# Mixer of a two-layer diffusion block: group averages asked for later and used inside the next tile's taps

### What does this kernel compute?

```python
m_lat = jnp.split(c_lat @ ada_w[i] + ada_b[i], 6, axis=-1)   # both layers; c_con likewise
...
u = h @ w_in                                     # 512 tokens x 1024 -> 1536
a_val, a_gate, f = jnp.split(u, [512, 1024], axis=-1)
a = conv31(a_val * sigmoid(a_gate)) + conv_b     # 31 taps along the sequence, one filter per channel
ag = a.reshape(..., 8, 64)                       # groups of 64 channels
mu, var = mean(ag), mean((ag - mu) ** 2)
an = (ag - mu) * rsqrt(var + EPS)
a = silu(an * ln_g + ln_b)
fr = fft2(f in 4 groups of 128, over sequence and channels).real
y = concat([a, fr]) @ w_out                      # 1024 -> 1024
x = x + m_lat[2] * rms_norm(y, g)
```

### What does the change do?

1. **Later requests.** PE does `mean(j)` after chunks 4, 7, 10 and `var(j)` after chunks 5, 8, 11, instead of after 3, 5, 7, 9 and 4, 6, 8, 10; three tiles instead of four are served among the chunks.
2. **Used inside the next tile's taps.** DVE runs `centre(j-1)` ahead of tap 10 of tile `j`, and `norm(j-1)` ahead of tap 22. `sq` and `sd` get other buffers for the later tiles (`sg`).
3. **The last tile beside the Fourier product.** `mean(3)` comes after the second and `var(3)` after the fourth group of the sequence transform; the channel transform waits for three tiles only. ACT's `silu(2)` comes amid the copies of the channel transform, `square(3)`, `std(3)` and `silu(3)` around those of the sequence transform.
4. **Conditioning parts.** Chunks 0 and 1 use none, so all later parts are used four places later; ACT's `raw(g)` stands at fixed places, the last one behind the last token tile. From part 34 (`LATE`) there are five slots, three of them in the region of `w_in`, so SP waits for all 12 chunks ahead of part 36.

```diff
-    return i % SLOTS if i < WIDE else SLOTS - 2 + i % 2
+    if i < WIDE:
+        return i % SLOTS
+    return SLOTS - 2 + (i % 2 if i < LATE else (i - LATE) % 5)
...
+        def sq(j):
+            return sg[:, 1, :] if j == CJ - 1 else P1[:].rearrange("p a b c -> p (a b c)")[:, (j % 2) * 512:(j % 2 + 1) * 512]
+        def sd(j):
+            return sg[:, 0, :] if j >= CJ - 2 else P1[:].rearrange("p a b c -> p (a b c)")[:, 1024 + (j % 2) * 512:1024 + (j % 2 + 1) * 512]
...
                 for i in range(KC, NPARTS):
+                    if i == LATE + 2:
+                        sp.wait_ge(u_done, CJ * 3)
                     ada_load(sp, m, io, i)
...
-                        if k % 4 == 3:
+                        if k % 4 == 3 and n >= 2:
                             ada(1)
...
-                    if n >= 3:
-                        if n == 3:
-                            pe.wait_ge(params_done, 1)
-                        if (n - 3) % 2 == 0 and n < 11:
-                            mean((n - 3) // 2)
-                        elif n < 11:
-                            var((n - 4) // 2)
+                    if n in (4, 7, 10):
+                        mean((n - 4) // 3)
+                    if n in (5, 8, 11):
+                        var((n - 5) // 3)
                 pe.wait_ge(f_done, 4)
-                pe.wait_ge(centred, CJ)
-                pe.wait_ge(std_done, CJ)
+                pe.wait_ge(centred, CJ - 1)
+                pe.wait_ge(std_done, CJ - 1)
...
                     mm.then_inc(seq_done, 1)
                     ada(1)
+                    if g == 1:
+                        mean(CJ - 1)
+                    if g == 3:
+                        var(CJ - 1)
...
+                    if n in (4, 7, 10):
+                        square((n - 4) // 3)
+                    if n in (5, 8, 11):
+                        std((n - 5) // 3)
+                    if n in (6, 9):
+                        silu((n - 6) // 3)
+                    if n == 5:
+                        raw(1)
+                    if n == 9:
+                        raw(2)
...
                     act.activation(P1[:, n // 2, 2 * (n % 2):2 * (n % 2) + 2, :], ...).then_inc(ch_out, 1)
-                    if n % 4 == 3:
-                        raw(1)
+                    if n == 3:
+                        silu(2)
...
                     act.activation(mixT[:, 4 + g, :], m.ps[:, g, :], ACT.Copy).then_inc(seq_out, 1)
-                    raw(1)
+                    if g == 1:
+                        raw(3)
+                        square(3)
+                std(3)
+                silu(3)
...
                     if t:
                         x_square(t - 1)
+                raw(5)
                 x_square(TT - 1)
...
                     for w in range(1, CONV_W):
+                        if w in between:
+                            between[w](j - 1)
...
                 for j in range(CJ):
-                    conv(j)
-                    if j:
-                        norm(j - 1)
-                    centre(j)
+                    conv(j, {10: centre, 22: norm} if j else {})
+                centre(CJ - 1)
                 norm(CJ - 1)
```

More of the change, by code:

```diff
@@ L39 @@
 SLOTS = 6
-WIDE = 26
+WIDE, LATE = 26, 34
 class Memory:
@@ L84, in modulation_buffers @@
     m.row = sb("ada_row", [P, 2, 512])
-    m.part_in = [m.sem(f"ada_part_in{i}") for i in range(SLOTS)]
+    m.part_in = [m.sem(f"ada_part_in{i}") for i in range(SLOTS + 3)]
     m.part_used = m.sem("ada_part_used")
@@ L109, in part_tile @@
 def part_tile(m, i):
-    at = part_slot(i) * 2 * D
-    return m.W[:, 0:2, :].rearrange("p a b -> p (a b)")[:, at:at + 2 * D]
+    slot = part_slot(i)
+    at = (slot if slot < SLOTS else slot + 2) * 2 * D
+    return m.W[:].rearrange("p a b -> p (a b)")[:, at:at + 2 * D]
 def ada_load(sp, m, io, i):
@@ L445, in mixer @@
         rstd4 = sb("rstd4", [P, TT])
-        sq = P1[:].rearrange("p a b c -> p (a b c)")[:, 0:1024].rearrange("p (j n) -> p j n", j=2)
-        sd = P1[:].rearrange("p a b c -> p (a b c)")[:, 1024:2048].rearrange("p (j n) -> p j n", j=2)
+        def sq(j):
+            return sg[:, 1, :] if j == CJ - 1 else P1[:].rearrange("p a b c -> p (a b c)")[:, (j % 2) * 512:(j % 2 + 1) * 512]
+        def sd(j):
+            return sg[:, 0, :] if j >= CJ - 2 else P1[:].rearrange("p a b c -> p (a b c)")[:, 1024 + (j % 2) * 512:1024 + (j % 2 + 1) * 512]
         junk = P1[:].rearrange("p a b c -> p (a b c)")[:, 2048:3072]
@@ L540, in var @@
                     pe.wait_ge(squared, j + 1)
-                    pe.matmul(m.ps[:, 6, :], gmean[:], sq[:, j % 2, :], start=True, stop=True).then_inc(var_done, 1)
+                    pe.matmul(m.ps[:, 6, :], gmean[:], sq(j), start=True, stop=True).then_inc(var_done, 1)
                 order = [x for j in range(CJ) for x in (CJ + j, j)] + [2 * CJ + g for g in range(4)]
@@ L564, in _ @@
                         mm.then_inc(params_turned, 1)
-                    if n >= 3:
-                        if n == 3:
-                            pe.wait_ge(params_done, 1)
-                        if (n - 3) % 2 == 0 and n < 11:
-                            mean((n - 3) // 2)
-                        elif n < 11:
-                            var((n - 4) // 2)
+                    if n == 5:
+                        pe.wait_ge(params_done, 1)
+                    if n in (4, 7, 10):
+                        mean((n - 4) // 3)
+                    if n in (5, 8, 11):
+                        var((n - 5) // 3)
                 pe.wait_ge(f_done, 4)
-                pe.wait_ge(centred, CJ)
-                pe.wait_ge(std_done, CJ)
+                pe.wait_ge(centred, CJ - 1)
+                pe.wait_ge(std_done, CJ - 1)
                 for n in range(2 * TT):
@@ L615, in std @@
                     act.wait_ge(var_done, j + 1)
-                    if j >= 2:
-                        act.wait_ge(normed, j - 1)
-                    act.activation(sd[:, j % 2, :], m.ps[:, 6, :], ACT.Sqrt, bias=m.eps[:]).then_inc(std_done, 1)
+                    if j == CJ - 1:
+                        act.wait_ge(normed, j)
+                    act.activation(sd(j), m.ps[:, 6, :], ACT.Sqrt, bias=m.eps[:]).then_inc(std_done, 1)
                 def silu(j):
@@ L627, in square @@
                         act.wait_ge(var_done, j - 1)
-                    act.activation(sq[:, j % 2, :], mixT[:, j, :], ACT.Square).then_inc(squared, 1)
+                    act.activation(sq(j), mixT[:, j, :], ACT.Square).then_inc(squared, 1)
                 def x_square(t):
@@ L635, in x_square @@
                     act.activation(xjunk, m.X[:, t, :], ACT.Square, accum_out=m.ssq[:, t:t + 1]).then_inc(x_sq, 1)
-                part = [KC]
                 def params(g):
@@ L647, in params, with raw @@
                                 act.dma_start(m.grow[32 * j:32 * j + 2, g % 2, :], io["norm_g"][layer, n, (j % 2) * 512:(j % 2 + 1) * 512].partition_broadcast(2)).then_inc(params_in[g % 2], 16)
[L649 to L659, removed]
+                def raw(g):
+                    act.wait_ge(m.part_used, (g + 1) * KC)
+                    if g >= 3:
+                        act.wait_ge(published[g - 2], 64)
+                    act.activation(m.row[:, g % 2, :], m.ps[:, (5, 7)[g % 2], :], ACT.Identity, bias=m.one[:, g:g + 1]).then_inc(raw_out, 1)
+                    if g + 2 < NG:
+                        params(g + 2)
                 def f_copy(g):
@@ L677, in _ @@
                         act.activation(sg[:, j % 2, :], m.ps[:, n % 4, :], ACT.Sigmoid).then_inc(gate_done, 1)
-                    raw(1)
[L679 to L685, removed]
+                    if n in (4, 7, 10):
[4 more added lines that the diff above has]
+                        silu((n - 6) // 3)
+                    if n == 5:
+                        raw(1)
+                    if n == 9:
+                        raw(2)
+                act.wait_ge(published[1], 64)
+                for i in range(2):
+                    act.dma_start(G[:, i, :], m.MOD[0, i, 2, :].partition_broadcast(P)).then_inc(gate_in, 16)
                 for n in range(2 * TT):
@@ L688, in _ @@
                     act.activation(P1[:, n // 2, 2 * (n % 2):2 * (n % 2) + 2, :], m.ps[:, 4 + 2 * (n % 2), :].rearrange("p (g c) -> p g c", g=2), ACT.Copy).then_inc(ch_out, 1)
-                    if n % 4 == 3:
[L690 to L693, removed]
+                    if n == 3:
+                        silu(2)
+                act.wait_ge(published[2], 64)
+                norm_rows_load(act, m, 0, 1, 2, m.rows_in)
                 for g in range(4):
@@ L696, in _ @@
                     act.activation(mixT[:, 4 + g, :], m.ps[:, g, :], ACT.Copy).then_inc(seq_out, 1)
-                    raw(1)
-                act.wait_ge(published[2], 64)
-                norm_rows_load(act, m, 0, 1, 2, m.rows_in)
+                    if g == 1:
[3 more added lines that the diff above has]
+                silu(3)
```

(17 more changed lines are left out.)

### What does the profiler show before the change?

One profiled execution on the slowest core, in us unless ns is written; L12 is line 12 of the kernel. 1 busy time (PEld: TensorE's weight loads), 2 busy tenths in 40 slices (PEclk: granted clock), 3 DMA queues, 4 the chain that ended last, 5 costly groups with the idle time before them and its releaser, 6 DMA issues. The chain is left out here.

```text
span 2000.2 us, 27311 instructions
## 1 busy us (share of the span) xinstructions
PE 1488.5 (74%) x7058; PEld 713.3 (36%) x7059; DVE 900.2 (45%) x1848; ACT 418.6 (21%) x839; POOL 362.6 (18%) x598
## 2 busy tenths in 40 slices
PE   5887896768898776787811999875877777777770
PEld 1222433333344333333301654533433333333330
DVE  1597014355564433545328120823644444444434
ACT  3012212112111221212212001721222222122221
POOL 0100010422222222222100000003322222222210
PEclk7898997879999988888965999987988988899895
DMA  9734655469999999999646511006999999999954
GB/s 349 301 126 167 215 188 197 175 234 374 381 384 371 393 379 382 350 367 389 265 163 253 182 62 44 1 27 264 376 390 398 406 389 380 371 390 390 367 226 161
DMA packets 124133, 561.56 MB, mean 281 GB/s; under 512 B 19601, under 2 KB 20897, under 8 KB 84655
## 3 DMA queue, kind: packets, MB, share of 16 engines
q1 hardware_dynamic: 103030, 519.57, 68.1%
q0 software_dynamic: 19200, 37.90, 5.8%
q10 hardware_dynamic: 1848, 3.43, 0.5%
HBM read 545.52 MB, written 32.10 MB: 289 GB/s over the span
## 5 line engine op out<-in xcount | busy, mean ns | idle before, releaser
L1394 PE MATMUL ps<-W,moe1e_xT 128*64 128x256 f32 x1984 | 276.8, 427 | 132.2 <-issue 110.7
L1394 PE MATMUL ps<-W,moe0e_xT 128*64 128x256 f32 x1632 | 227.9, 428 | 106.4 <-issue 97.3
L1474 DVE STREAM_TRANSPOSE moe0e_xT<-moe_xg 32x256 f32<-32x256 f32 x616 | 268.1, 435 | 83.3 <-issue 75.6
L1474 DVE STREAM_TRANSPOSE moe1e_xT<-moe_xg 32x256 f32<-32x256 f32 x528 | 229.7, 435 | 74.5 <-issue 50.1
L1394 PEld LDWEIGHTS ps<-W,moe1e_xT 128*64 128x64 f32 x1984 | 149.8, 152 | 261.5 <-issue 217.4
L1394 PEld LDWEIGHTS ps<-W,moe0e_xT 128*64 128x64 f32 x1632 | 123.8, 153 | 212.3 <-issue 176.9
L1492 DVE TENSOR_TENSOR moe0e_hf<-moe0e_sl,ps 128x256 f32<-128x256 f32 x64 | 26.9, 421 | 240.5 <-ACT moe0e_sl L1515 240.3
L1492 DVE TENSOR_TENSOR moe1e_hf<-moe1e_sl,ps 128x256 f32<-128x256 f32 x64 | 26.9, 421 | 230.7 <-ACT moe1e_sl L1515 230.6
L1397 PE MATMUL ps<-W,moe0e_xT 128*128 128x512 f32 x208 | 105.7, 656 | 24.9 <-issue 16.7
L1442 PE MATMUL ps<-W,moe1e_hfT 128*64 128x512 f32 x496 | 119.0, 601 | 3.0 <-issue 3.0
L555 PE MATMUL ps<-hT,W 128*128 128x512 f32 x192 | 96.9, 652 | 5.0 <-PEq L162 5.0
(11 more groups left out here) (312 smaller groups left out, 1633.2 us busy)
## 6 DMA issues: line engine op xcount, KB each, us to landing
W<-in_moe_w_gate SPq DMA_DIRECT2D x128, 1024.0 KB, 14.8
W<-in_moe_w_up SPq DMA_DIRECT2D x128, 1024.0 KB, 25.5
W<-in_moe_w_down SPq DMA_DIRECT2D x128, 1024.0 KB, 21.5
W<-in_ada_w SPq DMA_DIRECT2D x48, 1024.0 KB, 6.8
W<-y_scratch SPq DMA_DIRECT2D x18, 1024.0 KB, 14.5
W<-in_da_w_qkv SPq DMA_DIRECT2D x6, 2048.0 KB, 14.6
W<-in_cf_w_in SPq DMA_DIRECT2D x3, 2048.0 KB, 24.7
W<-in_cf_w_out SPq DMA_DIRECT2D x1, 4096.0 KB, 12.8
```

The costliest lines, as they stand in the source:

```text
L1394: mm = pe.matmul(up_bank(s)[j * SMALL:(j + 1) * SMALL, :, 0:P], xT[:, s % 2, k, 0:SMALL], up_weights(s, k)[:, :, j * P:(j + 1) * P], start ...
L1474: last = dve.transpose(xT[p * BLK:(p + 1) * BLK, s % 2, :, t * BLK:(t + 1) * BLK], xg[t * BLK:(t + 1) * BLK, s, :].rearrange("t (k p) -> t ...
```

### What were the times without the change?

| what | value |
|---|---|
| median of 3 runs | 1998.99 us (1994.4 to 2000.06) |
| the profiled execution's own time | 2001.97 us |
| its span | 2000.2 us |
| mixer block, first to last instruction | about 40.5 to 316.3 us |
| DVE busy in all | 900.2 us (45%), PE 1488.5 us (74%) |
| mean granted TensorE clock | 0.874 of 2.4 GHz |

### What happened to the run time?

The edit saved 1.5% of the run time.

| | before | with the change |
|---|---|---|
| median, runs of the prediction | 1996.76 us (4 runs) | 1967.98 us (4 runs), ratio 0.985, 95% interval 0.9827 to 0.9872 |
| median, taken once more | 1997.85 us (9 runs) | 1966.39 us (5 runs), ratio 0.9837, 0.9824 to 0.9851 |
| the profiled execution | 2001.97 us | 1963.70 us |

The kernel became 29 to 31 us faster, 1.5 to 1.6%; 31.5 was predicted.

A forecast was written before the change was run, and what follows sets the result against it. DVE bounds the mixer's first part, then PE works on after it instead of beside it. Terms 9.9 + 32.4 - 4.0 - 2.2 - 4.6 = 31.5 us take 1998.99 to 1968; range 1957 to 1985.

The forecast's parts named there:

- Term 1: Start: without conditioning parts in chunks 0 and 1, DVE starts at 58.1 instead of 68.05; 9.9 us gained.
- The unseen waits: Start: landing of chunk 1's weights and small constants; no wait taken, gain 1 us if weights landed at upper end.
- Term 2: DVE's taps: averages come with 5 us of slack ahead of tap 22, 6 for later tiles; waits cost nothing.
- Terms 3 and 4: Channel transform and last tile: output product starts at 201, not 243.33; 32.4 us gained besides the start's 9.9.
- The table load: ACT before the last root: copy and load, 1.9 us, hidden by PE's 2.1; by the skill, root 1.2 late.
- Term 5: Output product: four more parts lose 4.0 us, slower clock after PE's wait loses 2.2 (2.4 at most).
- Term 6: End of block: `raw(5)` behind the last tile holds the block until 320.9 instead of 316.3; 4.6 us lost.
- A: Mixer: DVE stops at tap 22 in three tiles because ACT comes late; 1979 to 1989 us; chance 0.14.
- B: Behind the mixer: experts' weights set the pace, so no gain; 1993 to 2005 us; chance 0.05.
- C: Mixer: PE becomes the bound at its low clock level; 52 us slower, 2051; chance 0.04.

The follow-up runs named there:

- second execution: The changed kernel, unaltered, run once more: ratio 0.9837 to the kernel before, mixer 245.3 us.
- the last tile before Fourier: Against the change, all four averages ahead of the channel transform again: ratio 0.9888 to the kernel before.
- a group earlier: Against the change, silu of tile 2 behind all channel-transform copies, last tile's variance after third sequence group, fourth row's copy-out behind last silu: ratio 0.9789 to before.

### What the prediction got right, point by point

**Term 1, the start.** Predicted 9.9 us, measured 10.4 (27.5 to 17.1 after the first matmul). The unseen waits cost nothing: no bracket at the turned parameters or at chunk 1. The half microsecond more comes from half chunks without a part between them: three from 49.13 took 10.57, so 3.52 each, where 3.65 was taken. Of the four parts only three had stood ahead of DVE's start; the fourth began at 67.84, as the value chunk ended (64.22 + 3.70).

**Term 2, the taps.** The slack held, and DVE never stopped. But which tiles are slow was misread: I took tiles 0 and 2 to be the slow ones, by their rows. With the change tile 0 takes 23.59, and the slow stretches lie in tiles 1 and 2, where POOL's row work now falls. The sum stayed the same (97.9 before, 97.6 after) because two rows' work still falls into the taps. The total of the term was right, its reason was not.

**Terms 3 and 4.** Predicted 32.4 besides the start, measured 33.4 (202.7 to 159.0, less 10.4). PE waited 4.63 in the channel transform (5 predicted) and 5.78 ahead of the output product (5.7).

**The table load.** The Trainium skill, "ScalarE: Activation LUTs", section "What ACT_TABLE_LOAD costs", has some 1.38 us of drain beside the 1.28 of each switch. No such drain shows here: the load starts at 191.12, 0.02 behind the copy (190.50 + 0.60), takes 1.28, and the root starts at 192.56, held by PE for 0.15.

**Term 5, the output product.** Predicted 6.2 us longer, measured 6.0 (7.4 in the second execution). Both halves of the term were off, and that they made up for each other is luck. In the two kernels whose output product starts at the upper level (the last tile before Fourier, and a group earlier) it takes 71.9, 4.6 more than before: that is the price of four parts, for which 4.0 was taken. What the low level adds to it is 1.4 here and 2.8 in the second execution, where the first half chunk took 5.11 and 6.47 instead of 3.70; 2.2 was taken, and "2.4 at most" does not hold.

**Term 6, the end of the block**, is the one that was mis-sized: 4.6 predicted, 6.4 measured. POOL's product took 2.13 us instead of 1.26, beside DVE's last addition (see the last section); and from the end of the issue (278.61 + 2.09) to ACT's next work 3.25 us passed where 1.9 + 0.3 was taken. How much of the 3.25 is the landing is not shown.

**The sum.** 10.4 + 33.4 - 6.0 - 6.4 = 31.4 us in the mixer, against 31.5; the misses of half a microsecond to two went both ways and cancelled, which is luck. The medians differ by 28.8 and, taken again, by 31.5. The rest of the 38 us between the two profiled executions lies in the opening (1.3) and behind the mixer (5.6), where the change does nothing.

**The rivals.** A (a smaller gain) needed DVE to stop ahead of tap 22: it never did. B (the mixer does not set the end) falls with the experts' first weights, asked for at 302.26 (below) instead of 334.95, 32.7 us earlier, which is the mixer's 31.4 and the opening's 1.3. It falls with the experiments too: what the mixer lost or gained by its length, the medians lost or gained within some 5 us, the same way each time. C (PE bound at the low level) fell with the granted clock of 1.00.

```profile
302.26 0.44 SPq L1096 DMA_DIRECT2D W<-in_moe_w_gate  x1
```

**Which part of the change brought it.** Taking single parts back costs 30 (later requests), 12.5 (inside the taps), 8.4 (last tile beside Fourier), 5 to 6 (no parts at the start) and 0 us (slots). That is more than the 31 of the whole, so the prices are not independent: each holds with the other parts there. What a part brings alone, in the kernel before, was not run. The later request is the one without which nothing is left.

### What carries over to other kernels?

Where one engine waits for another's result that nobody needs soon, ask for it after the work that is at hand: the gain is the waiting engine's work moved under the other's, and it is worked out from the slack at the place of use. Then look at what became last: here a copy-out moved behind the last tile set the block's end, and a `silu` in an in-order queue held the copies behind it; mending both gave 20 us more. Compare a stage by its own length in the traces, since the whole time scatters by more than such a term.

### What was not expected of the hardware?

DVE's multiply-adds of 128 x 512 run at 0.79 us each, but slower while POOL does tensor work. Six of them from 94.80 took 6.46 us in the trace of the change, while POOL did this:

```profile
94.80 6.46 DVE L751 SCALAR_TENSOR_TENSOR mix_mixT<-mix_apad,mix_pcol,mix_mixT 128x512 f32<-128x512 f32 x6
...
96.45 1.80 POOL L519 TENSOR_TENSOR ada_row<-ada_row,ada_brow 128x512 f32<-128x512 f32 x1 [55.17 <-ACT ada_row L667]
98.33 1.59 POOL L522 TENSOR_TENSOR ada_row<-ada_row,ada_grow 64x512 f32<-64x512 f32 x1
```

Each row's work costs DVE 1.76 us (25.35 - 23.59; 11.17 - 9.41; 8.82 - 7.05), and POOL's own operations stretch too: in the kernel before, the same addition took 1.26 us where DVE had no work (201.88 to 263.94):

```profile
207.00 1.26 POOL L507 TENSOR_TENSOR ada_row<-ada_row,ada_brow 128x512 f32<-128x512 f32 x1 [55.49 <-ACT ada_row L656]
```

With the row work cut to 8 columns the 1.76 us went, twice; and POOL's addition on these 8 columns took 0.74 and 0.48 us beside the taps, and 0.20 elsewhere. That the two engines slow each other is shown; by what they do so was not tried.

The block's end after the change reads as if they took turns. DVE's last addition is

```profile
274.88 2.31 DVE L782 TENSOR_TENSOR X<-X,mix_P 128x1024 f32<-128x1024 f32 x1
```

POOL's addition, begun 0.03 us ahead of it, took its usual 1.26 and ended at 276.11. DVE's ended 1.08 later, at 277.19 (alone it takes 1.22), and POOL's product, begun at 276.19, ended 1.13 after that. Not every pair does so: at 182.21 POOL's addition took 1.26 with DVE's centring inside it (182.41, 0.69), which reads one of its two inputs from the matmul's output `ps`.
